# RWKV-7 time mixing: recursion tiles cut to a chunk's own 64 columns, and the value-key outer products on GpSimd

## The chip, the cores and the metric

The kernel runs on one core of a Trainium2 chip. The metric is the device time of one whole execution in microseconds (us). A core has five engines with a queue each: TensorE (PE, matrix products; PEld is its weight load), VectorE (DVE), ScalarE (ACT), GpSimd (POOL) and SyncE (SP, which only starts DMAs here). They meet through semaphores alone. SBUF is the on-chip memory of 128 partitions, PSUM holds the results of TensorE in eight banks of 128 x 512 fp32.

## The reference, cut to what matters

One decoder step of two layers is computed: time mixing (RWKV-7), a dense feed-forward layer, sparse attention, a mixture of experts. The change touches the recursion of time mixing alone. For each of 16 heads a 64 x 64 state S runs over the tokens:

```
def step(S, inp):
    r_t, w_t, k_t, v_t, kk_t, a_t = inp
    sa = jnp.einsum('bhvk,bhk->bhv', S, -kk_t)
    S = S * w_t[:, :, None, :] + sa[..., None] * (kk_t * a_t)[:, :, None, :] + v_t[..., None] * k_t[:, :, None, :]
    return S, jnp.einsum('bhvk,bhk->bhv', S, r_t)
```

It runs over one prompt of 256 tokens, starting from a zero state, and over 8 sample sequences of 4 tokens each, starting from a given state. All is fp32.

## The kernel before, in words

`stage_wkv` does this recursion, and two unrelated pieces of work lie side by side in it.

The prompt is computed in chunks of 64 tokens (`CH`), with matrix products. Two chunks are a tile of 128 tokens, two such tiles with 8 heads each time give four rounds, m = 0 to 3. A round needs, for every head, products of keys with receptances and removal vectors (`fill` on PE, masked out of PSUM by `mask_products` on DVE into the tile `M`), and the inverse of a 64 x 64 triangular matrix per chunk. The inverse is built in five levels, l = 1 to 5, for two sets of four heads, st = 0 and 1: PE multiplies (`residue`), DVE masks the result (`mask_residue`, line 865), PE multiplies twice more (`deepen`), ACT copies both results to SBUF, and so on. Every tile of this is 128 x 128 for a head: the two chunks lie on the diagonal as 64 x 64 blocks, and the rest is masked to zero. After level 5 come `inverse_times` and, in the next round's levels 1 to 3, `read_state` (its result `h1` is added by DVE, line 871), `own_output` (`y2`), `state_map` (`m1`) and `state_add` (`m2`). The states of the chunks are then chained by `state_step` and `state_output`: chunk 1 in round 2, chunks 2 and 3 after the last round, in what is called the tail below.

Results that are not part of the levels go through two PSUM banks in turn (`side`), in a fixed order of uses that `side_uses` lists. A use has to wait until the one two places before has been read out of its bank (`reserve` on PE, released by `free` on DVE or ACT).

The samples are computed on DVE alone: 8 sequences x 16 heads fill the 128 partitions, and the 64 x 64 state of each is a row of 4096 columns, `Ss`. It is worked on in quarters of 1024 columns. A pair is two quarters of one token, x = 0 and 1, so there are 8 pairs. A pair has nine operations k = 0 to 8 for each quarter (lines 831 to 847): four products or sums into the scratch tile `tmp`, named `outer`, three updates of the state, and two reductions over keys (k = 1 and 8, with one input). Operation k = 5 is the outer product of a token's value and key, and k = 6 adds it to the state.

The order on each engine is the order in which the code is written. DVE does in every level: the two `mask_residue`, work for the next round or the last one, and then `PER_LEVEL` = 7 sample operations, which give PE and ACT the time for the rest of the level. The first sample operation waits for 24 small DMAs that spread the samples' vectors (`W.spread`).

GpSimd does nothing in this stage. It makes the masks two stages earlier, in `stage_rwkv_in`.

Of the kernel before, what the change touches and what calls it, by code (L numbers as in the profile page):

```python
# [6 lines left out]
ALU = mybir.AluOpType  # L7
# [5 lines left out]
P = 128  # L13
# [6 lines left out]
HD = 64  # L20
# [181 lines left out]
def stage_rwkv_in(nc, G, R, io, idle):  # L202

    with Scope(nc, "rin") as s:
# [35 lines left out]
        with nc.Block() as block:  # L240
# [39 lines left out]

            @block.sync
# [262 lines left out]
SAMPLE_OPS = 2 * 9 * 2 * DS  # L544
PER_LEVEL = 7


def side_uses():
# [8 lines left out]
    for i in range(8):  # L557
        use(("fill", 0, i))
    use(("abar", 0), ("z", 0))
    for m in range(4):  # L560
        if m:
            use(("h1", m - 1), ("y2", m - 1), ("m1", m - 1, 0), ("m1", m - 1, 1), ("m2", m - 1, 0), ("m2", m - 1, 1))
        if m < 3:
            for i in range(6):
                use(("fill", m + 1, i))
        if m == 2:
            use(("s", 1, 0), ("s", 1, 1))
        if m < 3:
            use(("fill", m + 1, 6), ("fill", m + 1, 7))
# [5 lines left out]
    use(("h1", 3), ("y2", 3), ("m1", 3, 0), ("m1", 3, 1), ("m2", 3, 0), ("m2", 3, 1))  # L575
# [5 lines left out]
def stage_wkv(nc, G, R, W, io, outer):  # L581

    W.y, W.ys = outer.sb("y", [P, 2, D]), outer.sb("y_sample", [P, DS, HD])
    with Scope(nc, "wkv") as s:
# [6 lines left out]
        M, Ss = s.sb("products", [P, 2, 8, 4, P]), s.sb("state_sample", [P, HD, HD])  # L591
# [8 lines left out]
        tile = lambda p: slice(P * p, P * p + P)  # L600
        state = lambda ch: M2[:, 0] if ch == 1 else Sab[:, ch % 2]
# [17 lines left out]
        with nc.Block() as block:  # L619
            @block.tensor  # L620
            def _(pe):
                def fill(m, i):
                    key, p, c, q = ("fill", m, i), m // 2, 4 * (m % 2) + i // 2, i % 2
                    reserve(pe, key)
                    f = slice(HD * q, HD * q + HD)
                    rhs = W.ar[f, c, :, tile(p)]
                    nc.tensor.matmul(side_of(key)[:, 0:256], W.kt[f, c, tile(p)], rhs, start=True, stop=True)
                    nc.tensor.matmul(side_of(key)[:, 256:512], W.bt[f, c, tile(p)], rhs, start=True, stop=True).then_inc(side_mm, 1)
# [9 lines left out]
                def z(m):  # L638
                    key = ("z", m)
                    reserve(pe, key)  # L640
                    emptied(pe, ("fill", m, 6))
                    emptied(pe, ("fill", m, 7))
                    for i in range(8):
                        h = 8 * (m % 2) + i
                        last = nc.tensor.matmul(side_of(key)[:, HD * i:HD * i + HD], M[:, m % 2, i, 0, :],
                                                W.vt[:, m // 2, HD * h:HD * h + HD], start=True, stop=True)
# [106 lines left out]
                for i in range(8):  # L753
                    fill(0, i)
# [2582 lines left out]
```

## Time and profile before

| | us |
|---|---|
| median of 3 runs | 2418.5 (2412.66 to 2420.95) |
| the profiled execution, its own time | 2427.26 |
| span of its profile | 2425.5 |
| DVE busy over the span | 1496.0 (62%) |
| PE busy over the span | 2084.4 (86%) |
| GpSimd busy over the span | 75.2 (3%) |

The profiled execution took 2427.26 us, 8.8 us more than the median of the runs; its span leaves 1.8 us outside. Stages follow one another: a stage ends on all engines before the next begins. The recursion is the stretch from about 240 to 520 us of the span. A share of the whole span says little on it; the rows below are taken from that stretch, and from one earlier stretch in which GpSimd and DVE both work.

### The profile page before, as it was taken

Reading aid. Unit: us, or ns where it says so; the run is one execution under the profiler, and the core shown is the slowest. Engines: PE = TensorE matmul, PEld = TensorE weight load, DVE = VectorE, ACT = ScalarE, POOL = GpSimd, SP = SyncE. Lnnn points to the kernel's source line nnn. Section 1 sums busy time; section 2 is a strip of 40 time slices with the busy share of each in tenths; the row PEclk is TensorE's granted clock in tenths of the full one; section 3 lists DMA queues with packets and bytes.
Section 4 is the critical chain, followed back from the end, with each engine's and each line's share of the span. In section 5 each row is a group of like instructions: output and inputs, shape, how many; then the busy total and the mean of one; then the engine's idle time right before and its main releaser. Section 6 shows DMA issues by size and latency. Waiting matters only on the chain. (4 is left out here: it accounts for less than half of the span.)

```text
span 2425.5 us, 30046 instructions
## 1 busy us (share of the span) xinstructions
PE 2084.4 (86%) x11680; PEld 1686.3 (70%) x11681; DVE 1496.0 (62%) x2086; ACT 1100.6 (45%) x1672; POOL 75.2 (3%) x110
## 2 busy tenths in 40 slices
PE   6976798756999788998975688669999999999997
PEld 4754788755999665555764466558888888888886
DVE  4125899863443205775126555258888888988985
ACT  3113132212343115775125344046777777777773
POOL 4000000000000000000010000000000000000000
PEclk8996789858999898998856798869999999999999
DMA  5100100022544536541011178369999999999992
GB/s 199 70 0 5 44 1 1 1 111 83 168 166 157 184 146 203 208 148 23 16 77 63 56 318 253 105 215 332 361 357 358 366 354 365 355 359 367 352 356 84
DMA packets 291220, 448.00 MB, mean 185 GB/s; under 512 B 41880, under 2 KB 254088, under 8 KB 288626
## 3 DMA queue, kind: packets, MB, share of 16 engines
q1 hardware_dynamic: 287324, 374.61, 45.9%
q0 software_dynamic: 3456, 71.30, 7.2%
q8 instruction: 95, 1.56, 0.3%
q14 instruction: 51, 0.42, 0.1%
q10 hardware_dynamic: 294, 0.11, 0.0%
HBM read 438.53 MB, written 14.85 MB: 187 GB/s over the span
## 5 line engine op out<-in xcount | busy, mean ns | idle before, releaser
L2866 DVE TENSOR_TENSOR moe.w_gate_up_lo<-mw.raw,moe.w_gate_up_hi 128x2048 fp32r<-128x2048 f32 x176 | 402.9, 2290 | 87.7 <-ACT moe.w_gate_up_hi L2809 86.6
L2809 ACT CAST moe.w_gate_up_hi<-mw.raw 128x2048 fp32r<-128x2048 f32 x176 | 337.8, 1920 | 115.6 <-PE moe.b L1120 111.2
L1118 PE MATMUL moe.b<-moe.w_gate_up_hi,moe.x_block_hi 128*128 128x512 f32 x704 | 284.0, 403 | 1.4 <-DVE moe.x_block_lo L2866 1.4
L1120 PE MATMUL moe.b<-moe.w_gate_up_hi,moe.x_block_lo 128*128 128x512 f32 x704 | 276.2, 392 | 0.0
L1119 PE MATMUL moe.b<-moe.w_gate_up_lo,moe.x_block_hi 128*128 128x512 f32 x704 | 275.5, 391 | 0.0
L2866 DVE TENSOR_TENSOR moe.w_down_lo<-mw.raw,moe.w_down_hi 128x2048 fp32r<-128x2048 f32 x88 | 201.3, 2288 | 14.3 <-ACT moe.w_down_hi L2815 14.3
L2815 ACT CAST moe.w_down_hi<-mw.raw 128x2048 fp32r<-128x2048 f32 x88 | 168.3, 1913 | 47.0 <-PE moe.b L1120 45.6
L1542 DVE COPY cmp.rows_t<-cmp.b 64x256 f32<-64x256 f32 (+1 forms) x288 | 114.1, 396 | 69.6 <-PE cmp.b L1507 66.2
L1118 PEld LDWEIGHTS moe.b<-moe.w_gate_up_hi,moe.x_block_hi 128*128 128x128 f32 x704 | 133.2, 189 | 29.7 <-DVE moe.x_block_lo L2866 1.8
L1120 PEld LDWEIGHTS moe.b<-moe.w_gate_up_hi,moe.x_block_lo 128*128 128x128 f32 x704 | 132.9, 189 | 28.5
L1119 PEld LDWEIGHTS moe.b<-moe.w_gate_up_lo,moe.x_block_hi 128*128 128x128 f32 x704 | 133.1, 189 | 27.9
L1118 PE MATMUL moe.b<-moe.w_down_hi,moe.hidden_t_hi 128*128 128x512 f32 x352 | 145.9, 414 | 1.7 <-DVE moe.hidden_t_lo L2866 1.7
L1530 PE MATMUL cmp.b<-cmp.rows_t,cw.w 128*128 128x512 f32 (+1 forms) x288 | 141.3, 578 | 0.3 <-issue 0.3
L1120 PE MATMUL moe.b<-moe.w_down_hi,moe.hidden_t_lo 128*128 128x512 f32 x352 | 138.4, 393 | 0.0
L1119 PE MATMUL moe.b<-moe.w_down_lo,moe.hidden_t_hi 128*128 128x512 f32 x352 | 137.4, 390 | 0.0
L1542 ACT COPY cmp.rows_t<-cmp.b 64x256 f32<-64x256 f32 (+1 forms) x288 | 99.7, 346 | 59.8 <-PE cmp.b L1507 56.9
L1118 PE MATMUL ffn.b<-ffn.xn_hi,ffn.w_hi 128*128 128x288 f32 x352 | 104.9, 298 | 16.6 <-DVE ffn.w_lo L1233 16.6
L1233 DVE TENSOR_TENSOR ffn.w_lo<-ffn.w,ffn.w_hi 128x4096 fp32r<-128x4096 f32 (+1 forms) x17 | 73.0, 4300 | 67.0 <-ACT ffn.w_hi L1207 67.0
L1119 PE MATMUL ffn.b<-ffn.xn_lo,ffn.w_hi 128*128 128x288 f32 x352 | 104.4, 297 | 0.0
L1120 PE MATMUL ffn.b<-ffn.xn_hi,ffn.w_lo 128*128 128x288 f32 x352 | 104.1, 296 | 0.0
L362 PE MATMUL rin.b<-rin.xm,rin.w_rkv 128*128 128x288 f32 x384 | 93.4, 406 | 0.0
L362 PEld LDWEIGHTS rin.b<-rin.xm,rin.w_rkv 128*128 128x128 f32 x384 | 72.9, 190 | 20.4 <-issue 0.4
(583 smaller groups left out, 3943.3 us busy)
## 6 DMA issues: line engine op xcount, KB each, us to landing
mw.raw<-in_moe_w_gate SPq DMA_DIRECT2D x176, 512.0 KB, 5.9
mw.raw<-in_moe_w_up SPq DMA_DIRECT2D x176, 512.0 KB, 7.9
mw.raw<-in_moe_w_down SPq DMA_DIRECT2D x176, 512.0 KB, 6.8
rin.w_rkv<-in_rw_w_rkv SPq DMA_DIRECT2D x3, 4096.0 KB, 17.2
ffn.w<-in_ffn_w_gate SPq DMA_DIRECT2D x11, 1024.0 KB, 5.2
ffn.w<-in_ffn_w_up SPq DMA_DIRECT2D x11, 1024.0 KB, 7.6
ffn.w<-in_ffn_w_down SPq DMA_DIRECT2D x10, 1024.0 KB, 6.9
out_win_kv_sample<-in_state_win_kv SPq DMA_DIRECT2D x1, 8128.0 KB
```

What stands on the lines that cost most here:

```text
L362: last = nc.tensor.matmul(b[:, 0:NT], big[:, (n - 3) % 2, k, P * c:P * c + P], xm[:, n % 2, k, :], start=(k == 0), stop=(k == DC - 1))
L1118: nc.tensor.matmul(out, w_hi, x_hi, start=start, stop=False)
L1119: nc.tensor.matmul(out, w_hi, x_lo, start=False, stop=False)
L1120: return nc.tensor.matmul(out, w_lo, x_hi, start=False, stop=stop)
L1233: nc.vector.tensor_tensor(WL[:, n % 2, 0:size(n)], w, WH[:, n % 2, 0:size(n)], ALU.subtract).then_inc(ready, 1)
L1530: last = nc.tensor.matmul(o, w1[:, x, i].rearrange("p j h -> p (j h)"), XT[:, x, i, :, 0:m], start=(i == 0), stop=(i == PAIRS - 1))
L1542: last = copy(packed[HD * h:HD * h + HD, q], turned_rows[HD * q:HD * q + HD, h])
L2809: nc.scalar.copy(wgu_hi[:, h % 3], raw_gu(t, x)).then_inc(gu_high, 1)
L2815: nc.scalar.copy(wd_hi[:, t % 2], raw_d(t)).then_inc(d_high, 1)
L2866: return nc.vector.tensor_tensor(out, x, high, ALU.subtract)
```

## The change

It has two parts.

First, the tiles of the prompt's recursion hold for each token only the 64 columns of its own chunk: partitions 0 to 63 the first chunk's, 64 to 127 the second's. A product that was one matmul of 128 x 128 becomes two of 64 x 64, in opposite corners of the array (`for r in chunks`). The masks of the second chunk are moved to columns 0 to 63, by four copies on GpSimd two stages earlier. DVE's and ACT's operations on these tiles are half as wide; `mask_products` handles two heads in one operation; `h1` takes two uses of the side banks instead of one, each read by its own DVE operation. The tile `Ss` moves to the other end of SBUF.

Second, the outer product of operation k = 5 is made by GpSimd into four buffers in turn (`vk`), and DVE adds it to the state directly. A pair has eight operations for each quarter, and a level has six sample operations, not seven.

```
-SAMPLE_OPS = 2 * 9 * 2 * DS
-PER_LEVEL = 7
+VK = 4
+SAMPLE_OPS = 2 * 8 * 2 * DS
+PER_LEVEL = 6
...
-            use(("h1", m - 1), ("y2", m - 1), ("m1", m - 1, 0), ("m1", m - 1, 1), ("m2", m - 1, 0), ("m2", m - 1, 1))
+            use(("h1", m - 1, 0), ("h1", m - 1, 1), ("y2", m - 1), ("m1", m - 1, 0), ("m1", m - 1, 1), ("m2", m - 1, 0), ("m2", m - 1, 1))
...
-        tt, T, U = s.sb("inv_t", [P, 2, 8, P]), s.sb("inv", [P, 2, 4, P]), s.sb("u", [P, 2, 4, P])
+        tt, T, U = s.sb("inv_t", [P, 2, 8, CH]), s.sb("inv", [P, 2, 4, CH]), s.sb("u", [P, 2, 4, CH])
...
                 def residue(m, l, st):
                     pe.wait_ge(t_ev, 10 * m + 2 * (l - 1) + st + 1)
                     for h in range(4):
-                        last = nc.tensor.matmul(u_bank[st][:, P * h:P * h + P], M[:, m % 2, 4 * st + h, 2, :], T[:, st, h, :],
-                                                start=True, stop=True)
+                        for r in chunks:
+                            last = nc.tensor.matmul(u_bank[st][r, CH * h:CH * h + CH], M[r, m % 2, 4 * st + h, 2, :],
+                                                    T[r, st, h, :], start=True, stop=True)
                     last.then_inc(u_mm, 1)
...
                 def own_output(m):
                     key = ("y2", m)
                     reserve(pe, key)
                     for i in range(8):
-                        o, h = side_of(key)[:, HD * i:HD * i + HD], 8 * (m % 2) + i
-                        nc.tensor.matmul(o, M[:, m % 2, i, 3, :], Gt[:, i // 2, 1, i % 2, :], start=True, stop=False)
-                        last = nc.tensor.matmul(o, M[:, m % 2, i, 1, :], W.vt[:, m // 2, HD * h:HD * h + HD], start=False, stop=True)
+                        h = 8 * (m % 2) + i
+                        for r in chunks:
+                            nc.tensor.matmul(side_of(key)[r, HD * i:HD * i + HD], M[r, m % 2, i, 3, :],
+                                             Gt[r, i // 2, 1, i % 2, :], start=True, stop=False)
+                        for r in chunks:
+                            last = nc.tensor.matmul(side_of(key)[r, HD * i:HD * i + HD], M[r, m % 2, i, 1, :],
+                                                    W.vt[r, m // 2, HD * h:HD * h + HD], start=False, stop=True)
                     last.then_inc(side_mm, 1)
...
+            @block.gpsimd
+            def _(pool):
+                pool.wait_ge(W.spread, 16 * 6 * DS)
+                for j in range(4 * DS):
+                    pair, x = divmod(j, 2)
+                    t, lo = pair // 2, SQ * (2 * (pair % 2) + x)
+                    if j >= VK:
+                        was = j - VK
+                        pool.wait_ge(sampled, 16 * (was // 2) + 10 + was % 2 + 1)
+                    nc.gpsimd.tensor_tensor(vk[:, j % VK], W.sv[:, 3, t, lo:lo + SQ].unsqueeze(2).to_broadcast([P, SQ, HD]),
+                                            W.sv[:, 2, t, :].unsqueeze(1).to_broadcast([P, SQ, HD]), ALU.mult).then_inc(vk_made, 1)
...
                     elif k == 5:
-                        last = op(o, over_v(W.sv[:, 3, t, vs]), over_k(2, t), ALU.mult)
+                        dve.wait_ge(vk_made, 2 * pair + x + 1)
+                        last = op(S, S, vk[:, (2 * pair + x) % VK], ALU.add)
                     elif k == 6:
-                        last = op(S, S, o, ALU.add)
-                    elif k == 7:
                         last = op(o, S, over_k(0, t), ALU.mult)
...
-                        if m < 3 and l == 4:
-                            mask_products(m + 1, 2)
-                            mask_products(m + 1, 3)
-                            start_inverse(m + 1, 0)
-                        if m < 3 and l == 5:
-                            mask_products(m + 1, 6)
-                            mask_products(m + 1, 7)
-                            start_inverse(m + 1, 1)
+                        if m < 3 and l in (4, 5):
+                            start_inverse(m + 1, l - 4)
                         for n in range(PER_LEVEL):
                             sample(PER_LEVEL * (5 * m + l - 1) + n)
-                        if m < 3 and l == 3:
-                            mask_products(m + 1, 0)
-                            mask_products(m + 1, 1)
-                        if m < 3 and l == 4:
-                            mask_products(m + 1, 4)
-                            mask_products(m + 1, 5)
+                        if m < 3 and l in (3, 4):
+                            mask_products(m + 1, l - 3)
```

On GpSimd, from the end of `stage_rwkv_in` through the stage of the recursion, where before only the barriers of two stages stood (`v_times_k` are the four buffers, `samples_spread` the small DMAs, `sample_ops` DVE's count of sample operations, line 66 the clearing of semaphores):

```order
L282 COPY masks.mask_products<-masks.mask_products 64x4x64 [waits rin.const_step]
L283 COPY masks.level<-masks.level 64x6x64
L284 COPY masks.level<-g.ident 64x64
...
L66 ISA x16
L832 UNCONDITIONAL_BRANCH
L841 TENSOR_TENSOR wkv.v_times_k<-rw.sv 128x1024 [waits rw.samples_spread]
L841 TENSOR_TENSOR wkv.v_times_k<-rw.sv 128x1024 x3
L841 TENSOR_TENSOR wkv.v_times_k<-rw.sv 128x1024 [waits wkv.sample_ops] x12
L626 UNCONDITIONAL_BRANCH
```

Four copies and sixteen products of 1024 columns were added. The first four products start with DVE's first sample operation, each of the others when DVE has added the product four places before it.

On DVE, round 0, level 2 to the mask work of level 4. Before (`outer` is the scratch tile, `u` the residue, `products` the tile `M`, `inv_t` the transposed inverse):

```order
L837 TENSOR_TENSOR wkv.outer<-wkv.sa_sample,rw.sv 128x1024 [waits wkv.sample_ops]
L839 TENSOR_TENSOR wkv.state_sample<-wkv.state_sample,wkv.outer 128x1024 [waits wkv.sample_ops] x2
L841 TENSOR_TENSOR wkv.outer<-rw.sv 128x1024 [waits wkv.sample_ops] x2
L843 TENSOR_TENSOR wkv.state_sample<-wkv.state_sample,wkv.outer 128x1024 [waits wkv.sample_ops] x2
L865 TENSOR_TENSOR wkv.u<-wkv.u,masks.level 128x512 [waits wkv.u_products] x2
L845 TENSOR_TENSOR wkv.outer<-wkv.state_sample,rw.sv 128x1024 [waits wkv.sample_ops] x2
L847 TENSOR_REDUCE rw.y_sample<-wkv.outer 128x16 [waits wkv.sample_ops] x2
L831 TENSOR_TENSOR wkv.outer<-wkv.state_sample,rw.sv 128x1024 [waits wkv.sample_ops] x2
L833 TENSOR_REDUCE wkv.sa_sample<-wkv.outer 128x16 [waits wkv.sample_ops]
L853 TENSOR_TENSOR wkv.products<-wkv.side,masks.mask_products 128x512 [waits wkv.side_products] x2
```

The same place on DVE now:

```order
L868 TENSOR_TENSOR wkv.outer<-wkv.sa_sample,rw.sv 128x1024 [waits wkv.sample_ops] x2
L870 TENSOR_TENSOR wkv.state_sample<-wkv.state_sample,wkv.outer 128x1024 [waits wkv.sample_ops] x2
L873 TENSOR_TENSOR wkv.state_sample<-wkv.state_sample,wkv.v_times_k 128x1024 [waits wkv.v_times_k_made,wkv.sample_ops] x2
L896 TENSOR_TENSOR wkv.u<-wkv.u,masks.level 128x256 [waits wkv.u_products] x2
L875 TENSOR_TENSOR wkv.outer<-wkv.state_sample,rw.sv 128x1024 [waits wkv.sample_ops] x2
L877 TENSOR_REDUCE rw.y_sample<-wkv.outer 128x16 [waits wkv.sample_ops] x2
L862 TENSOR_TENSOR wkv.outer<-wkv.state_sample,rw.sv 128x1024 [waits wkv.sample_ops] x2
L884 TENSOR_TENSOR wkv.products<-wkv.side,masks.mask_products 128x2x256 [waits wkv.side_products] x2
```

The two outer products (line 841 before) have left DVE's queue, the update behind them has a second wait, and the mask operation is half as wide; the two masks of `mask_products` now cover four heads instead of two.

On PE, the end of the last level and the start of the tail. Before (line 684 is `inverse_times`, `g` is the inverse times its right sides, lines 704 and 705 are `own_output`, line 713 is `state_map`):

```order
L684 MATMUL wkv.side<-wkv.a_and_z,wkv.inv_t 128x2x64 [waits wkv.side_free1,wkv.side_free0,wkv.inv_t_copied]
L684 MATMUL wkv.side<-wkv.a_and_z,wkv.inv_t 128x2x64 x3
L695 MATMUL wkv.side<-wkv.products,wkv.g 64x128 [waits wkv.side_free1,wkv.side_free0]
L695 MATMUL wkv.side<-wkv.products,wkv.g 64x128 x7
L704 MATMUL wkv.side<-wkv.g,wkv.products 128x64 [waits wkv.side_free1]
L705 MATMUL wkv.side<-rw.vt,wkv.products 128x64
...
L713 MATMUL wkv.side<-rw.bht,wkv.g 128x128 [waits wkv.side_free0]
```

The same place on PE now:

```order
L706 MATMUL wkv.side<-wkv.a_and_z,wkv.inv_t 64x2x64 [waits wkv.side_free1,wkv.side_free0,wkv.inv_t_copied]
L706 MATMUL wkv.side<-wkv.a_and_z,wkv.inv_t 64x2x64 x7
L719 MATMUL wkv.side<-wkv.products,wkv.g 64x64 [waits wkv.side_free1,wkv.side_free0]
L719 MATMUL wkv.side<-wkv.products,wkv.g 64x64 x15
L729 MATMUL wkv.side<-wkv.g,wkv.products 64x64 [waits wkv.side_free1]
L732 MATMUL wkv.side<-rw.vt,wkv.products 64x64 x2
...
L741 MATMUL wkv.side<-rw.bht,wkv.g 128x128 [waits wkv.side_free0]
```

The places are the same, but `h1` (line 695, now 719) fills both side banks, so the wait in line 729 is now for the bank that holds one half of `h1`, which DVE reads; before it was for a bank that ACT had read.

## Rows read from the trace of the kernel before

**Rows 1.** Stretches: us, busy PE, PEld, DVE, ACT, POOL, granted clock, DMA share, GB/s.

```profile
261.00:490.00 229.00, 190.96 (x1503) 177.88 (x1501) 213.05 (x225) 63.17 (x118) 0.00 (x0) 0.89 0.00 1
...
310.00:320.00 10.00, 9.73 (x92) 9.18 (x91) 9.10 (x10) 2.74 (x5) 0.00 (x0) 1.00 0.01 2
...
412.00:422.00 10.00, 9.62 (x62) 8.47 (x62) 5.53 (x9) 0.00 (x0) 0.00 (x0) 0.54 0.00 0
...
490.00:525.00 35.00, 24.56 (x191) 23.06 (x189) 16.18 (x20) 4.58 (x11) 0.00 (x0) 0.54 0.14 54
```

**Rows 2.** DVE's groups from 242 to 500 us: count, busy us, mean ns, idle before.

```profile
L865 DVE TENSOR_TENSOR wkv.u<-wkv.u,masks.level 128x512 f32<-128x512 f32 x40 | 26.1, 682 | 16.8 <-PE wkv.u L658 16.7
L853 DVE TENSOR_TENSOR wkv.products<-wkv.side,masks.mask_products 128x512 f32<-128x512 f32 x32 | 20.7, 682 | 19.7 <-PE wkv.side L628 19.5
L841 DVE TENSOR_TENSOR wkv.outer<-rw.sv 128x1024 f32<-128x1024 f32 x16 | 18.9, 1215 | 0.0
```

**Rows 3.** DVE in order of time: start, us, what, count, idle before.

```profile
221.33 0.42 DVE L471 TENSOR_TENSOR der.work<-rw.bt,rw.wc 128x256 f32<-128x256 f32 x1
...
226.37 0.41 DVE L472 TENSOR_TENSOR der.work<-rw.kt,rw.wc 128x256 f32<-128x256 f32 x1
...
261.06 2.36 DVE L831 TENSOR_TENSOR wkv.outer<-wkv.state_sample,rw.sv 128x1024 f32<-128x1024 f32 x2 [1.49 <-DMA rw.sv<-der.work]
263.33 2.34 DVE L833 TENSOR_REDUCE wkv.sa_sample<-wkv.outer 128x16 f32<-128x1024 f32 x2
...
268.99 1.28 DVE L865 TENSOR_TENSOR wkv.u<-wkv.u,masks.level 128x512 f32<-128x512 f32 x2
270.19 1.21 DVE L837 TENSOR_TENSOR wkv.outer<-wkv.sa_sample,rw.sv 128x1024 f32<-128x1024 f32 x1
...
291.49 0.69 DVE L860 TENSOR_TENSOR wkv.products<-wkv.products,g.ident 128x512 f32<-128x512 f32 x1
...
292.82 1.21 DVE L833 TENSOR_REDUCE wkv.sa_sample<-wkv.outer 128x16 f32<-128x1024 f32 x1
...
492.79 0.67 DVE L871 TENSOR_TENSOR rw.ar<-rw.ar,wkv.side 128x512 f32<-128x512 f32 x1
```

**Rows 4.** DVE's and PE's waits in round 2, in order of time.

```profile
432.97 2.07 PE L684 MATMUL wkv.side<-wkv.a_and_z,wkv.inv_t 128*128 128x128 f32 x8 [7.17 <-DVE rw.y L898]
...
441.27 0.69 DVE L865 TENSOR_TENSOR wkv.u<-wkv.u,masks.level 128x512 f32<-128x512 f32 x1 [7.75 <-PE wkv.u L658]
```

**Rows 5.** DVE and GpSimd at once, two stages earlier, then each alone.

```profile
26.66 2.28 DVE L296 TENSOR_TENSOR rin.xx<-rin.xn 128x2040 f32<-128x2040 f32 x1
26.71 2.38 POOL L247 TENSOR_SCALAR_AFFINE_SELECT masks.mask_products<-g.blk 128x128 f32<-128x128 f32 x1 [23.93 <-POOLq L66]
...
49.80 4.92 DVE L308 SCALAR_TENSOR_TENSOR rin.xm<-rin.xx,g.pv,rin.xn 128x288 f32<-128x288 f32 x8 [4.57 <-PE rin.b L327]
51.33 0.55 POOL L277 TENSOR_TENSOR masks.level<-g.ident,masks.level 128x128 f32<-128x128 f32 x1
51.96 0.55 POOL L274 TENSOR_TENSOR masks.level<-masks.level,masks.mask_products 128x128 f32<-128x128 f32 x1
...
62.51 3.52 DVE L308 SCALAR_TENSOR_TENSOR rin.xm<-rin.xx,g.pv,rin.xn 128x288 f32<-128x288 f32 x8 [7.79 <-PE rin.b L327]
```

**Rows 6.** GpSimd's instructions of one line: ns min/median/max.

```profile
L247 POOL TENSOR_SCALAR_AFFINE_SELECT masks.mask_products<-g.blk x3: 294/310/2380, 26.7 to 29.5; 128x128 f32<-128x128 f32 x3
```

**Rows 7.** PE in order of time (records), and weight loads of one line, as rows 6.

```profile
315.49 1.09 PE L695 MATMUL wkv.side<-wkv.products,wkv.g 128*64 128x128 f32 x16
412.38 3.31 PE L738 MATMUL wkv.side<-wkv.m 64*64 64x64 f32 x32 [6.47 <-DVE wkv.products L853]
493.52 3.09 PE L713 MATMUL wkv.side<-rw.bht,wkv.g 64*128 64x128 f32 x16 [2.84 <-DVE rw.ar L871]
1261.94 0.90 PE L2327 MATMUL prm.early<-cp.k_cmp,cp.q 64*128 64x16 f32 x8
...
L2327 PEld LDWEIGHTS prm.early<-cp.k_cmp,cp.q x64: 188/188/330, 1261.7 to 1352.9; 64*128 64x128 f32 x64
```

More of the change, by code:

```diff
@@ L555, in use @@
             uses[name] = len(uses)
-    for i in range(8):
-        use(("fill", 0, i))
+    for y in range(2):
+        use(("fill", 0, y, 0), ("fill", 0, y, 1))
     use(("abar", 0), ("z", 0))
@@ L600, in stage_wkv @@
         tile = lambda p: slice(P * p, P * p + P)
+        chunks = tuple(slice(CH * j, CH * j + CH) for j in range(2))
         state = lambda ch: M2[:, 0] if ch == 1 else Sab[:, ch % 2]
@@ L621, in _, with fill @@
             def _(pe):
[L622 to L628, printed above, removed]
+                def fill(m, y):
+                    for q in range(2):
+                        reserve(pe, ("fill", m, y, q))
+                    for n, src in enumerate((W.kt, W.bt)):
+                        for cc in range(2):
+                            for q in range(2):
+                                for j in range(2):
+                                    f, c = slice(HD * q, HD * q + HD), 4 * (m % 2) + 2 * y + cc
+                                    ts = slice(P * (m // 2) + CH * j, P * (m // 2) + CH * j + CH)
+                                    at = 256 * cc + P * n
+                                    o = side_of(("fill", m, y, q))[chunks[j], at:at + P].rearrange("s (a t) -> s a t", a=2)
+                                    last = nc.tensor.matmul(o, src[f, c, ts], W.ar[f, c, :, ts], start=True, stop=True)
+                                if n == 1 and cc == 1:
+                                    last.then_inc(side_mm, 1)
                 def abar(m):
@@ L746, in state_output @@
                         for m in (2 * (ch // 2), 2 * (ch // 2) + 1):
-                            emptied(pe, ("h1", m))
+                            for j in range(2):
+                                emptied(pe, ("h1", m, j))
                         for c in range(DC):
@@ L751, in state_output @@
                         last.then_inc(side_mm, 1)
-                for i in range(8):
-                    fill(0, i)
+                for y in range(2):
+                    fill(0, y)
                 abar(0)
@@ L856, in start_inverse @@
                 def start_inverse(m, st):
                     at = M[:, m % 2, 4 * st:4 * st + 4, 2, :]
-                    emptied(dve, ("fill", m, 4 * st + 2))
-                    emptied(dve, ("fill", m, 4 * st + 3))
-                    step(op(at, at, four(G.ident[:, :]), ALU.add))
-                    op(tt[:, m % 2, 4 * st:4 * st + 4, :], at, four(G.level[:, 0, :]), ALU.mult).then_inc(first, 1)
+                    for q in range(2):
+                        emptied(dve, ("fill", m, st, q))
@@ L898, in state_output @@
                         free(op(y, y, side_of(key)[rows, :].rearrange("t (c v) -> t c v", c=DC), ALU.add), key)
-                for i in range(8):
-                    mask_products(0, i)
-                    if i % 4 == 3:
-                        start_inverse(0, i // 4)
+                for st in range(2):
+                    mask_products(0, st)
+                    start_inverse(0, st)
                 for m in range(4):
```

109 lines of the change are left out of this document (59 added, 50 removed).

## The prediction

> **What bounds the kernel now.** I read the stretches of the stage first, then DVE's groups, then DVE and PE in order of time. From 261 to 490 us DVE is busy 213 of 229 us and PE 191 [rows 1]. DVE is the engine that sets the pace: in front of its sample operations it has no idle time at all, and of its masks only the residue's wait for PE, 16.8 us [rows 2]. The loop starts at 261.06 us, when DVE is let go by the small DMAs that spread the samples' vectors, and ends at 493.46, with the addition of `h1` (492.79 + 0.67) [rows 3]: 232.4 us. In front of it the masks of round 0 are done while those DMAs are under way, so work that gets shorter there only lengthens DVE's wait for them, 1.49 us before [rows 3], and is counted at nothing. The four copies of masks lie two stages earlier, where DVE works beyond 62 us [rows 5]: hidden too. Behind the loop lies the tail, in which PE's products and DVE's additions take turns, at a granted clock of 0.54 of the full one, so mostly at the lower of its two levels, 1.2 GHz [rows 1]. The stages behind start when this one ends, so what the loop and the tail gain or lose is the gain or loss of the kernel.
>
> **DVE's work in the loop.** I count from start to start. An operation of 1024 columns costs 2.27 / 2 = 1.135 us (261.06 to 263.33), one of 512 columns 1.20 / 2 = 0.60 (268.99 to 270.19), one of 256 columns 5.04 / 15 = 0.336 (the first and the last of sixteen, 221.33 to 226.37) [rows 3]. Half the width thus saves 0.264.
>
> - Operation k = 5 goes: 16 x 1.135 = 18.2 us [rows 2, 3].
> - `mask_residue`: 40, of which 38 stand behind 261.06: 38 x 0.264 = 10.0.
> - `mask_products`: 32 operations of 512 columns become 16 as wide. In the loop 24 become 12: 12 x 0.60 = 7.2 [rows 2, 3].
> - `start_inverse`: 8 pairs of operations, 6 in the loop. A pair takes 1.33 us (291.49 to 292.82) and loses twice 0.264: 6 x 0.53 = 3.2 [rows 3].
> - The addition of `h1`: four of 0.60 become eight of 0.336: 0.3 more.
>
> Together 38.3 us less, if nothing else changes.
>
> **GpSimd's work beside it.** Nothing in the trace shows a product of 1024 columns on GpSimd, so its price comes from a stretch where both engines work. A mask instruction of GpSimd, 0.29 to 0.31 us else, took 2.38 us when it started 0.05 us behind a DVE operation with two SBUF inputs that ran 2.28 us [rows 5, 6]. Later eight DVE operations of 288 columns took 4.92 us while GpSimd did products of 128 columns every 0.63 us, and 3.52 us alone: 0.615 instead of 0.44 each, one for one with GpSimd's [rows 5]. The two engines thus exclude each other, instruction by instruction. A GpSimd product of 128 columns cost DVE at least 1.40 us / 7.8 = 0.18 us. It held DVE for at most 0.615 minus the time in which DVE itself reads, 288 x 1.045 ns = 0.30 (the slope from 512 to 1024 columns, 0.535 us): 0.32. Scaled to 1024 columns: 1.44 to 2.56 us. I take 2.15, nearer to the upper end, because of DVE's 0.44 some 0.14 lay outside its reading and hid a part of the hold, and of 1.135 only 0.07 does.
>
> The Trainium skill (SBUF — State Buffer, section "Who interferes with whom") says the same as a rule: a DVE instruction with two SBUF inputs contends with a GpSimd instruction that reads SBUF, and the later one waits for the whole of the other. The trace agrees, with 2.38 us against 0.31. [...]
>
> How often DVE is held follows from the order. Reductions have one SBUF input and the masks read PSUM, so I let them run on. Each of the twelve later products is released when k = 5 of its quarter ends. The first of a pair takes its turn when the second k = 5 ends and holds up k = 6; the second takes its turn behind that k = 6 and holds up the other one. So nearly each holds an operation with two SBUF inputs for its whole length. Where a level ends between k = 5 and k = 6 (pairs 0 and 3), two masks, 0.67 us, run meanwhile, and in pair 3 `h1` too. Of the four at the start, one lies beside the two reductions k = 1. That leaves 12 x 2.15 - 2.3 for the twelve and 2.15 + 2.15 + 1.45 for the four: 29 us of the 38.3 come back. With 1.44 and 2.56 it is 19 and 35; were every hold hidden, nothing, as in the case above where DVE lost nothing.
>
> **PE and ACT.** Two records are one fp32 matmul. In one corner of the array, at a granted clock of 0.54, 32 records of 64 x 64 x 64 take 3.31 us, 0.10 each; at a clock of 1.00, where 128 columns take as long, 16 records of 128 columns in alternate column halves take 1.09, under 0.07 each [rows 1, 7]. In alternate row halves 8 records take 0.90, 0.11 each, though a weight load of theirs takes 0.19 or more [rows 7]. So halves work beside each other. Two opposite corners are not shown; they differ in rows and in columns, so I let them overlap: 0.05 us a record at the lower clock. The chain of a plain level, from a mask to the next residue, is then 5 sets of 16 records, 4 us, under six sample operations of 6.8 us: no wait. In a level with `state_add` it is 6.2 us for that (twice line 713's 3.09 [rows 7]), 6 sets of 0.8 and up to 3.3 for a `fill`: 11 to 14 us at the lower clock, against 7 to 11 us of DVE work with its holds; at the higher clock about half. Before, 16 of 229 us were without DVE work [rows 1], 7.75 of them in round 2, where PE itself had waited 7.17 for DVE to empty a side bank [rows 4]; that chain stays, a bit shorter, and the waits for `mask_products` in level 5 go. I take waits for unchanged: 0, with -6 if the clock stays high and +8 if it stays low. In the tail, where each product has 64 rows, the clock is granted at 0.54 although PE is busy 24.6 of 35 us [rows 1]; so the low end counts. ACT's copies get narrower and were never late.
>
> **The tail.** `own_output` of the last round ran beside sample operations before. Now its first PSUM bank is one that DVE empties with `h1`, behind all sample operations. PE waits there already for `h1` (2.84 us before line 713) [rows 7], so 64 records come on the path: 64 x 0.05 = 3.3 us, less 0.3, since the first half of `h1` frees the bank earlier: +3. Bounds: 1.5 at the higher clock, 6.3 if the corners do not overlap. GpSimd is done by then, and clears its semaphores as before.
>
> **The sum.** -38.3 + 29 + 0 + 3 = -6. The profiled execution took 2427.3 us, so 2421; the median of the runs is 8.8 us below it, 2418.5, so 2412.
>
> **The rivals.**
> - *The holds are hidden.* GpSimd would have to get its turn only beside reductions and masks. For it: a pair has four reductions, 4.5 us, as long as two products; in the first case above DVE kept its turn. Against: in the second GpSimd got its turn after each DVE operation. Half hidden gives -38.3 + 14 + 3 = -21, 2397; all hidden, with shorter chains, -38.3 - 3 + 3, 2380.
> - *PE's chains at the lower clock become the bound (slower).* In `state_add`'s levels and at the end of each round DVE would wait 2 to 4 us, about 8 us in all, beside holds at their upper price (35) and a tail of 6: -38.3 + 35 + 8 + 6 = +11, 2429. It decides when holds, waits and tail exceed 38.3 + 7.3 = 45.6 us, against 32 in the forecast. For it: the clock of the tail. Against: a level has six sample operations and their holds as cover, and chains of one level overlap with the next's.
> - *The corners do not overlap.* Then each set of records costs 1.65 us at the lower clock and `own_output` 6.6: in each later round levels 1, 3 and 5 have 130 to 200 records, 16 to 20 us against 8 to 11 of DVE. Nine such levels, some 10 us each over the forecast: 2502. Against: row halves and column halves do overlap [rows 7].
> - *The outer products save nothing but the tiles do.* That is the forecast itself in its parts: k = 5 alone would be -18.2 + 29 = +11, the narrow tiles -20 + 3.
>
> **How the numbers follow.** Forecast 0.6, with its own range 2403 to 2422 (holds of 19 to 35, rounded, and waits of a few us). Hidden holds 0.17, low clock 0.18, no overlap 0.05. A tenth of the chance lies below 2392 and a tenth above 2432: that is the range. A measurement of this kernel can tell about 0.3%, 7.3 us, from no change: 2411.2 and 2425.8. Of the forecast's 0.6 I put 0.26 below the first, 0.32 between them, 0.02 above; of the low clock's 0.18 0.05 between them. So faster 0.26 + 0.17 = 0.43, same 0.37, slower 0.20.
>
> **What would show it.** In the changed profile: line 896 near 0.42 us and 884 at half its count; k = 6, line 875, and other two-input operations with some at 3 us and over beside a GpSimd product, reductions at 1.21 always; GpSimd products of 2 to 5 us as recorded, waiting included; the loop's start near 261 and its end near 485 to 489; line 729 of the last round behind the last line 904. Wrong would be line 875 at 1.2 us throughout (the first rival), or DVE idle in front of line 896 by more than 25 us in all (the second).

## The result, and the profile after

The changed kernel takes 2386.8 us (median of 4 runs, 2379.6 to 2387.2) against 2415.6 for the kernel before on the same chip: ratio 0.9874, 95% interval 0.9853 to 0.9894, some 30 us less. The forecast was 2412 in a range of 2392 to 2432; the time lies 5 us below the range.

DVE's groups of the changed kernel, 255 to 493 us, in the columns of [rows 2]. 862 is k = 0, 866 k = 2, 875 k = 6, 864 and 877 the two reductions, 896 `mask_residue`, 884 `mask_products`, 892 the second operation of `start_inverse`:

```profile
L875 DVE TENSOR_TENSOR wkv.outer<-wkv.state_sample,rw.sv 128x1024 f32<-128x1024 f32 x16 | 30.2, 1924 | 0.0
L862 DVE TENSOR_TENSOR wkv.outer<-wkv.state_sample,rw.sv 128x1024 f32<-128x1024 f32 x16 | 22.2, 1427 | 7.6 <-DMA rw.sv<-der.work 7.6
L866 DVE TENSOR_TENSOR wkv.state_sample<-wkv.state_sample,rw.sv 128x1024 f32<-128x1024 f32 x16 | 20.1, 1294 | 0.0
L870 DVE TENSOR_TENSOR wkv.state_sample<-wkv.state_sample,wkv.outer 128x1024 f32<-128x1024 f32 x16 | 18.8, 1214 | 0.0
...
L877 DVE TENSOR_REDUCE rw.y_sample<-wkv.outer 128x16 f32<-128x1024 f32 x16 | 18.7, 1204 | 0.0
L896 DVE TENSOR_TENSOR wkv.u<-wkv.u,masks.level 128x256 f32<-128x256 f32 x38 | 14.4, 411 | 6.7 <-PE wkv.u L677 6.6
L884 DVE TENSOR_TENSOR wkv.products<-wkv.side,masks.mask_products 128x512 f32<-128x512 f32 x12 | 7.6, 676 | 0.0
L892 DVE TENSOR_TENSOR wkv.inv_t<-wkv.products,masks.level 128x256 f32<-128x256 f32 x6 | 4.1, 689 | 0.2
```

Operations that nothing holds take 1.214 us (1024 columns, line 870) and 0.41 (256, line 896). What lies above that is the time in which GpSimd holds DVE: 16 x (1.924 + 1.427 + 1.294 - 3 x 1.214) + 6 x (0.689 - 0.41) = 16.0 + 1.7 = 17.7 us. No reduction is longer than usual.

In order of time, DVE and then GpSimd (start, us, line, count, idle before), in pair 1, where GpSimd got its turn at once (306.96), in pair 4, where it did not (377.45), at the longest wait for PE, and at the end of the loop and of the tail (the last line is that of the kernel before):

```profile
306.96 5.77 DVE L875 TENSOR_TENSOR wkv.outer<-wkv.state_sample,rw.sv 128x1024 f32<-128x1024 f32 x2
...
377.45 2.35 DVE L875 TENSOR_TENSOR wkv.outer<-wkv.state_sample,rw.sv 128x1024 f32<-128x1024 f32 x2
379.73 1.27 DVE L884 TENSOR_TENSOR wkv.products<-wkv.side,masks.mask_products 128x512 f32<-128x512 f32 x2
...
382.03 2.01 DVE L892 TENSOR_TENSOR wkv.inv_t<-wkv.products,masks.level 128x256 f32<-128x256 f32 x1
...
411.89 0.89 DVE L896 TENSOR_TENSOR wkv.u<-wkv.u,masks.level 128x256 f32<-128x256 f32 x2 [6.02 <-PE wkv.u L677]
...
462.61 0.73 DVE L904 TENSOR_TENSOR rw.ar<-rw.ar,wkv.side 128x256 f32<-128x256 f32 x2
...
488.49 2.29 DVE L1070 TENSOR_REDUCE rout.stats<-rw.y 128x32 f32<-128x2048 f32 x1 [4.09 <-PEq L626]
...
520.38 2.29 DVE L1047 TENSOR_REDUCE rout.stats<-rw.y 128x32 f32<-128x2048 f32 x1 [4.09 <-PEq L619]
```

```profile
305.99 5.66 POOL L841 TENSOR_TENSOR wkv.v_times_k<-rw.sv 128x1024 f32<-128x1024 f32 x2 [21.19 <-DVE wkv.state_sample L873]
...
376.47 7.28 POOL L841 TENSOR_TENSOR wkv.v_times_k<-rw.sv 128x1024 f32<-128x1024 f32 x2 [17.21 <-DVE wkv.state_sample L873]
```

At 306.96 a pair of k = 6 takes 5.77 us instead of 2.35: two holds of 1.71. In pair 4 GpSimd has been released at 376.47, as early as in pair 1, and still both k = 6 run unheld; GpSimd's two products end at 383.75 (376.47 + 7.28). Reckoned back at 1.90 us each (experiment 2), the first ran beside the masks from 379.73 on; the trace does not show its start by itself. The second costs DVE 1.6 us at 382.03. In pair 2 no operation of DVE is longer than usual.

The loop now runs from 261.10 to 463.34 (462.61 + 0.73), 202.2 us against 232.4. The tail, from there to the next stage's first DVE operation, takes 25.15 us against 26.92 (493.46 to 520.38). In the loop DVE waits 14.7 us for PE before and 7.4 after. These are the two views (who waits for what: us in total, times, longest), first before, then after:

```profile
DVE wkv.u L865 <- PE wkv.u L658: 10.8, 6, 7.8
DVE wkv.products L853 <- PE wkv.side L628: 2.1, 4, 1.3
...
DVE rw.ar L871 <- PE wkv.side L695: 1.0, 3, 0.3
DVE wkv.state L884 <- PE wkv.side L738: 0.8, 2, 0.6
```

```profile
DVE wkv.u L896 <- PE wkv.u L677: 6.6, 3, 6.0
DVE wkv.state L917 <- PE wkv.side L766: 0.8, 2, 0.6
```

The stretches, columns of [rows 1]: the loop and three parts of the tail after, and, in the second fence, the whole tail before:

```profile
261.00:463.00 202.00, 125.40 (x2716) 120.51 (x2716) 194.06 (x204) 45.48 (x115) 46.30 (x16) 0.78 0.01 2
...
463.00:466.50 3.50, 3.44 (x64) 3.44 (x64) 0.34 (x2) 0.00 (x0) 0.00 (x0) 0.50 0.02 5
466.50:472.20 5.70, 5.42 (x54) 5.08 (x50) 0.00 (x0) 2.79 (x7) 0.00 (x0) 0.95 0.00 0
472.20:477.50 5.30, 4.02 (x66) 3.67 (x64) 3.43 (x6) 0.73 (x2) 0.00 (x0) 0.99 0.00 0
```

```profile
493.00:521.00 28.00, 23.88 (x184) 22.51 (x184) 9.25 (x14) 3.99 (x10) 0.00 (x0) 0.50 0.03 9
```

PE is busy 66 us less in the loop (125.4 against 191.6). In the tail it does `own_output` at 1.2 GHz, 3.4 us, and the 11 us behind it at 2.4; before, the whole tail ran at 1.2. So with masks and outer product as counted: -38.3 + 17.7 - 7.3 - 1.8 = -29.7 of the stage's -31.9 us (loop -30.2, tail -1.8, by rounding); some 2 us are not assigned. The two profiled executions lie 40.1 us apart, so 8 us of that are outside this stage; the medians lie some 30 apart.

### The profile page after: what moved, and what is told of

The parts are those of the page before. It is cut to its first block and busy times, and to the rows that moved or that the text cites. A ratio compares the mean times of both kernels' runs of the same rounds, so it can differ in the third digit from the quotient of the medians.

```text
span 2385.4 us, 32955 instructions
## 1 busy us (share of the span) xinstructions
PE 2002.0 (84%) x13120; PEld 1616.1 (68%) x13121; DVE 1469.6 (62%) x2058; ACT 1083.4 (45%) x1672; POOL 122.4 (5%) x130
## 5 line engine op out<-in xcount | busy, mean ns | idle before, releaser
L1141 PEld LDWEIGHTS moe.b<-moe.w_gate_up_hi,moe.x_block_hi 128*128 128x128 f32 x704 | 133.1, 189 | 29.7 <-DVE moe.x_block_lo L2889 1.8
```

Source lines behind the costliest of these rows:

```text
L1141: nc.tensor.matmul(out, w_hi, x_hi, start=start, stop=False)
```

## Experiments

The theory was: GpSimd's holds gave back what the outer products saved, and the narrow tiles bring the gain, by shorter DVE work and by shorter PE pieces. Ratios are to the kernel before, with 95% intervals.

**1. Tiles only.** The sample operations as before the change, nine to a quarter and seven to a level, and no GpSimd part:

```diff
-PER_LEVEL = 6
...
+PER_LEVEL = 7
...
                     elif k == 5:
-                        dve.wait_ge(vk_made, 2 * pair + x + 1)
-                        last = op(S, S, vk[:, (2 * pair + x) % VK], ALU.add)
+                        last = op(o, over_v(W.sv[:, 3, t, vs]), over_k(2, t), ALU.mult)
                     elif k == 6:
+                        last = op(S, S, o, ALU.add)
+                    elif k == 7:
```

> The 64-column tiles alone: VectorE makes the value-key outer products itself again (9 sample operations, 7 a level), and GpSimd has nothing to do in the loop. Theory (what VectorE saved by giving the outer products away, 18.2 us, it lost again beside GpSimd, 17.7 us counted in the trace): as the changed kernel within some 5 us, 2387 us (2382 to 2392), ratio to before 0.988; the k=6 and k=0 operations all at 1.14 to 1.2 us and none held. Rival A (the long operations beside GpSimd are not GpSimd's doing and would stand without it too, so giving the products away did save 18 us): 2405 us, ratio 0.9955. Rival B (the tiles bring only their own VectorE time, 20 us, and the shorter waits came with the outer products): 2395 us, ratio 0.9915.

2382.3 us, 0.9858 (0.9842 to 0.9875): the whole gain. Released as in the change, the outer products on GpSimd add nothing beyond the intervals; rivals A and B fall. The sample operations k = 0 (line 850) and the product ahead of the second reduction (line 864) are at their bare length, and the loop ends at 463.79, where the changed kernel's does:

```profile
L864 DVE TENSOR_TENSOR wkv.outer<-wkv.state_sample,rw.sv 128x1024 f32<-128x1024 f32 x16 | 18.9, 1216 | 0.0
...
L850 DVE TENSOR_TENSOR wkv.outer<-wkv.state_sample,rw.sv 128x1024 f32<-128x1024 f32 x16 | 18.9, 1215 | 7.5 <-DMA rw.sv<-der.work 7.5
```

**2. Products released beside reductions.**

```diff
-                    if j >= VK:
-                        was = j - VK
-                        pool.wait_ge(sampled, 16 * (was // 2) + 10 + was % 2 + 1)
+                    pool.wait_ge(sampled, 16 * (pair - 1) + 14 if pair and x == 0 else 16 * pair + 2 + 2 * (j == 1))
```

> The changed kernel, but GpSimd starts each product only when VectorE has a pair of reductions ahead: after the k=6 operations (the pair's outputs are reduced) for one, after the k=0 operations for the other. In the changed kernel no reduction took over 1.214 us beside GpSimd. Theory (a product costs VectorE only beside an operation with two SBUF inputs): the 17.7 us of longer operations fall to 2 to 5 us, the time to 2373 us (2369 to 2379), ratio to before 0.982. Rival (GpSimd gets its turns from VectorE whatever VectorE runs, or the products outlast the reductions by enough to hold the next operation each time): 16 x 1 us or more stay, 2383 to 2390 us.

2373.2 us, 0.9822 (0.9805 to 0.9839). Fifteen of sixteen products now take 1.90 us beside a reduction and cost DVE nothing. The second one, released beside k = 2, took 2.81 and cost 1.7:

```profile
264.32 2.81 POOL L839 TENSOR_TENSOR wkv.v_times_k<-rw.sv 128x1024 f32<-128x1024 f32 x1 [0.29 <-DVE wkv.sa_sample L862]
278.70 1.90 POOL L839 TENSOR_TENSOR wkv.v_times_k<-rw.sv 128x1024 f32<-128x1024 f32 x1 [11.57 <-DVE wkv.outer L873]
```

```profile
264.16 4.05 DVE L864 TENSOR_TENSOR wkv.state_sample<-wkv.state_sample,rw.sv 128x1024 f32<-128x1024 f32 x2
```

The Trainium skill (SBUF — State Buffer, "Who interferes with whom") says that a reduction never contends with GpSimd on this chip; with reductions at 1.208 us here, the trace agrees.

**3. GpSimd writes without reading.** The value-key term is left out of the states:

```diff
-                    nc.gpsimd.tensor_tensor(vk[:, j % VK], W.sv[:, 3, t, lo:lo + SQ].unsqueeze(2).to_broadcast([P, SQ, HD]),
-                                            W.sv[:, 2, t, :].unsqueeze(1).to_broadcast([P, SQ, HD]), ALU.mult).then_inc(vk_made, 1)
+                    nc.gpsimd.memset(vk[:, j % VK], 0.0).then_inc(vk_made, 1)
```

> The changed kernel, but GpSimd writes zeros into its buffer instead of the product (it reads nothing; the value-key term is left out of the states), released as in the changed kernel. Theory (what holds VectorE is GpSimd's reading of two inputs from SBUF): no VectorE operation of the loop over 1.3 us, 17 us less than the changed kernel, 2370 us (2366 to 2375), ratio to before 0.981. Rival (any GpSimd work in SBUF holds it, its writes too): some 8 to 17 us of long operations stay, 2379 to 2387 us.

2372.4 us, 0.9813 (0.9798 to 0.9827), and the operation that was held most is bare:

```profile
L874 DVE TENSOR_TENSOR wkv.outer<-wkv.state_sample,rw.sv 128x1024 f32<-128x1024 f32 x16 | 18.8, 1214 | 0.0
```

```profile
272.51 0.95 POOL L841 MEMSET wkv.v_times_k<- 128x1024 f32 x1 [9.70 <-DVE wkv.state_sample L872]
```

Writing 1024 columns beside the same operations holds nothing. Together with experiment 2 this shows that a hold needs both: GpSimd reading SBUF, and an operation of DVE with two inputs from SBUF beside it.

**4. Successive matmuls in the same corner.** For lines 667 to 705 (first inverse, residue, both products of `deepen`, `inverse_times`), here one of them:

```diff
-                    for h in range(4):
-                        for r in chunks:
+                    for r in chunks:
+                        for h in range(4):
```

> The changed kernel with the four heads of a piece in an inner loop and the two corners in the outer one, for the first inverse, residue, both deepen products and inverse times: successive matmuls use the same 64x64 corner instead of opposite ones. Theory (opposite corners work at the same time, which halves the PE pieces between two VectorE masks, and this took the 8 us of waits): the pieces take twice as long (a residue of two halves 3.3 us at the lower clock, not 1.66), PE's busy time in the loop goes from 125 to some 185 us, VectorE's waits for PE come back from 8 to some 16 us, 2395 us (2390 to 2400), ratio to before 0.9915. Rival A (the waits went since the masks are shorter and come at other places, whatever PE does): 2387 us as the changed kernel. Rival B (the corners do not work at the same time in the changed kernel either): 2387 us with the PE pieces as long as there.

2393.8 us, 0.9905 (0.9891 to 0.992). The time is as the theory had it, but not by the means that it named: PE's busy time rose to 141.5 us, not 185. PE in order of time at the full clock, the changed kernel first: a set of 16 records follows the other every 0.47 us there, and every 0.53 to 0.58 us here. Here the last records of one set and the first of the next lie mixed (418.88 to 419.05), so the two corners still work at once there; whether that is all that kept the pieces short is not shown.

```profile
415.21 0.63 PE L688 MATMUL wkv.t<-wkv.u,wkv.inv_t 64*64 64x64 f32 x16
415.68 0.63 PE L693 MATMUL wkv.tt<-wkv.inv_t,wkv.u 64*64 64x64 f32 x16
416.14 0.63 PE L688 MATMUL wkv.t<-wkv.u,wkv.inv_t 64*64 64x64 f32 x16
```

```profile
418.35 0.74 PE L688 MATMUL wkv.t<-wkv.u,wkv.inv_t 64*64 64x64 f32 x13
418.88 0.27 PE L693 MATMUL wkv.tt<-wkv.inv_t,wkv.u 64*64 64x64 f32 x1
...
419.46 0.27 PE L688 MATMUL wkv.t<-wkv.u,wkv.inv_t 64*64 64x64 f32 x1
```

DVE's waits for PE rose from 7.4 to 12.4 us, most of it in one place (9.64 us, 6.02 in the changed kernel). There PE was also at the lower clock, 0.51 against 0.72 from 405.5 to 412 us of the changed kernel, so what the order of the corners adds by itself cannot be told apart:

```profile
405.50:415.00 9.50, 9.50 (x108) 8.84 (x108) 0.00 (x0) 2.62 (x5) 0.00 (x0) 0.51 0.01 2
```

```profile
415.03 0.98 DVE L896 TENSOR_TENSOR wkv.u<-wkv.u,masks.level 128x256 f32<-128x256 f32 x2 [9.64 <-PE wkv.u L677]
```

In the profiled run loop and tail (260.22 to 491.57) are only 4.0 us longer; the rest of the 7 lies outside it or between runs, and is left open. So a cleaner test:

**5. Each piece twice.** For the residue and both products of `deepen`:

```diff
-                    for h in range(4):
+                    for h in (0, 1, 2, 3) * 2:
```

> The changed kernel, but PE computes each residue and both deepen products twice (the same matmuls to the same places again), so that a piece between two VectorE masks is about as long as before the change: PE's busy time in the loop from 125 to some 200 us (192 before the change). Theory (VectorE's waits for PE fell from 16 to 8 us since the 64-column pieces are half as long): the waits go back to 14 to 18 us, 2394 us (2390 to 2401), ratio to before 0.991. Rival (the waits fell since the masks now stand at other places among the sample operations; PE's pieces were never late but at one place): 2387 us as the changed kernel, within 3.

2399.1 us, 0.9927 (0.9903 to 0.9951). DVE waits 19.6 us for PE, now at many places, as before the change:

```profile
323.48 0.42 DVE L896 TENSOR_TENSOR wkv.u<-wkv.u,masks.level 128x256 f32<-128x256 f32 x1 [2.47 <-PE wkv.u L677]
...
361.83 0.42 DVE L896 TENSOR_TENSOR wkv.u<-wkv.u,masks.level 128x256 f32<-128x256 f32 x1 [2.52 <-PE wkv.u L677]
```

The rival falls: the length of PE's pieces sets these waits. The time is some 12 us above the changed kernel's, more than the 7 expected, and the waits lie above the 14 to 18 expected. Of the profiled run the loop is 9.4 us longer: 12.2 more of waits and 4 less of holds (13.6 us by the groups); about 1 us is not assigned.

**6. `own_output` first in the last round**, in PE's idle time: in the list of side uses and on PE (with a wait there for `g`),

```diff
-    use(("h1", 3, 0), ("h1", 3, 1), ("y2", 3), ...
+    use(("y2", 3), ("h1", 3, 0), ("h1", 3, 1), ...
...
+                own_output(3)
                 read_state(3)
-                own_output(3)
```

> The changed kernel, but in the last round own_output comes ahead of the addition of h1 (its side bank and its place on PE), in time in which PE waits for VectorE, so that its 3.4 us leave the tail. The loop is as in the changed kernel. [...] Rival (the tail is the sum of its pieces, each as long as in the changed kernel): 21.7 us of tail, 2383 us.

2391.1 us, 0.9892 (0.9875 to 0.9908), by the intervals not to be told from the changed kernel's time. With 3.4 us of PE work less the tail became longer, 26.57 us (460.11 to 486.68) instead of 25.15, so the rival falls. But what I had expected, 23.5 to 26 us of tail and 2387 us, because `state_map` and `state_add` would bring the clock up in `own_output`'s place, falls too. They did not: the clock stayed at 0.50 through the whole tail, as it did before the change, where `state_map` came first as well:

```profile
459.83 3.09 PE L743 MATMUL wkv.side<-rw.bht,wkv.g 64*128 64x128 f32 x16 [7.81 <-DVE rw.ar L906]
```

```profile
460.00:486.00 26.00, 23.70 (x184) 22.26 (x184) 8.27 (x13) 3.99 (x10) 0.00 (x0) 0.50 0.00 1
```

**7. The same, with PE kept busy ahead of the tail**, by seven products into a bank that nothing reads any more:

```diff
                 read_state(3)
+                for i in range(7):
+                    nc.tensor.matmul(u_bank[0][:, 0:512], G.ident[:, :], W.vt[:, 0, 0:512], start=True, stop=True)
```

> The kernel with own_output first in the last round (its tail took 26.57 us at a granted clock of 0.50 throughout, after PE had stood idle for 7.8 us), with 7 matmuls of 128x128 by 128x512 more on PE in that idle time, into a bank that nothing reads any more. Theory (PE comes out of the idle time at 1.2 GHz, and without it at 2.4): the clock stays near 1.0 over state_map and state_add, the tail is 20 to 22.5 us, the time 2385 us (2382 to 2388) where that kernel's was 2391. Rival (the tail's clock has another cause, or the pieces' length does not count there): 26 to 27 us of tail and 2391 us; the 7 matmuls could also outlast the idle time and add 1 to 5 us.

2386.4 us, 0.9878 (0.9856 to 0.99): the interval overlaps that of experiment 6, so the gain is read from the tails in the profiles, 21.24 us (462.76 to 484.00) instead of 26.57. The same 16 records of `state_map` take 1.71 us instead of 3.09:

```profile
455.36 6.28 PE L823 MATMUL wkv.u<-rw.vt,g.ident 128*128 128x512 f32 x14
462.48 1.71 PE L743 MATMUL wkv.side<-rw.bht,wkv.g 64*128 64x128 f32 x16 [0.85 <-DVE rw.ar L908]
```

```profile
464.00:468.00 4.00, 3.72 (x35) 3.41 (x34) 0.00 (x0) 1.87 (x6) 0.00 (x0) 1.00 0.00 0
472.00:480.00 8.00, 7.89 (x91) 7.48 (x89) 5.38 (x8) 0.00 (x0) 0.00 (x0) 0.58 0.01 3
```

So what PE did ahead of the tail sets its clock: with the products in the idle time the first 10 us run at 2.4 GHz, then the clock falls again. The length of the idle time does not decide it alone. In the changed kernel PE had been idle for longer, 10.5 us, and there the clock rose behind `own_output`:

```profile
463.06 0.48 PE L729 MATMUL wkv.side<-wkv.g,wkv.products 64*64 64x64 f32 x4 [10.54 <-DVE rw.ar L904]
```

Why `own_output`, 64 records alternating between two corners, brings the clock up, and `state_map` and `state_add` do not, no run shows.

**8. When does GpSimd get its turn?** Both products of a pair released after k = 3 of the pair before:

```diff
+                    if j >= 2:
+                        pool.wait_ge(sampled, 16 * (pair - 1) + 8)
```

> The changed kernel, but GpSimd's two products of a pair are both released when the k=3 operations of the pair before are done, ahead of three pairs of two-input operations (k=4, 5, 6) and a pair of reductions. Theory A (beside two-input operations GpSimd gets a turn each time, at 1.71 us of VectorE's): 14 products held, 23.9 us, and 4.8 us for the first pair's, 28.7 us in place of 17.7 us, 2398 us (2394 to 2402), ratio to before 0.9925. Theory B (whether it gets a turn is decided by small differences in time; in pairs 2 and 4 of the changed kernel it did not and waited for a reduction or a mask from PSUM): some pairs not held, 10 to 22 us of holds, 2380 to 2391 us, POOL's spans of two products 6.9 us and more in those pairs.

2390.5 us, 0.9891 (0.9873 to 0.9908). Theory A falls, and theory B is borne out: by the groups the holds are 21.3 us, not 28.7, and GpSimd's two products of a pair span anything from 3.94 to 9.06 us:

```profile
273.71 9.06 POOL L840 TENSOR_TENSOR wkv.v_times_k<-rw.sv 128x1024 f32<-128x1024 f32 x2 [8.61 <-DVE wkv.outer L867]
297.90 3.94 POOL L840 TENSOR_TENSOR wkv.v_times_k<-rw.sv 128x1024 f32<-128x1024 f32 x2 [15.13 <-DVE wkv.outer L867]
```

What decides whether GpSimd comes in between two back-to-back DVE operations was not found.

**9 to 11. What follows from it.** On the timed products of experiment 2, first the two gaps that are left to DVE are filled, each alone. `h1` ahead of the last 8 sample operations:

```diff
                 for n in range(20 * PER_LEVEL, SAMPLE_OPS):
+                    if n == SAMPLE_OPS - 8:
+                        read_state(3)
                     sample(n)
-                read_state(3)
```

> The kernel with timed products (2373 us), with the last round's additions of h1 ahead of the last 8 sample operations instead of behind them. Those 8 take 9.1 us and can run while VectorE waits 10.4 us for state_map and state_add in the tail. Theory (PE and ScalarE set the tail's start, from the addition of h1): 9 us less, 2364 us (2361 to 2369), ratio to before 0.9785. Rival (h1 is not there yet at the new place, or the 8 operations end later than state_add and hold up the state step): 2 to 5 us less only, 2368 to 2371 us.

2363.2 us, 0.9782 (0.9758 to 0.9806); of the wait of 10.4 us in the tail 0.61 is left:

```profile
446.94 0.69 DVE L910 TENSOR_TENSOR wkv.state_decayed<-wkv.state,rw.wc 128x512 f32<-128x512 f32 x1 [0.61 <-ACT wkv.m L996]
```

Five sample operations behind `state_output` of round 2 (`EXTRA` is 5, and those behind them are counted on by it):

```diff
                             state_output(1)
+                            for n in range(15 * PER_LEVEL, 15 * PER_LEVEL + EXTRA):
+                                sample(n)
```

> The kernel with timed products (2373 us), with 5 sample operations moved from behind the loop to where VectorE waits 6.4 us for the last round's first residue (behind state_output of round 2). They take 5.7 us. Theory (that wait is PE's chain of inverse times, transposes, z and residue, and VectorE's work there does not lengthen it): 5.7 us less, 2367.5 us (2365 to 2371), ratio to before 0.979. Rival (the same wait comes back behind, since PE then starts each later residue when VectorE has less left to cover it): 2371 to 2374 us.

2365.3 us, 0.9786 (0.9769 to 0.9803); the wait of 6.4 us is down to 0.61:

```profile
399.31 0.89 DVE L895 TENSOR_TENSOR wkv.u<-wkv.u,masks.level 128x256 f32<-128x256 f32 x2 [0.61 <-PE wkv.u L678]
```

And both, with 5 sample operations a level in round 3 so that 8 are left for the end:

```diff
+                        at = PER_LEVEL * (5 * m + l - 1) if m < 3 else 15 * PER_LEVEL + EXTRA + 5 * (l - 1)
+                        for n in range(at, at + (PER_LEVEL if m < 3 else 5)):
...
+                read_state(3)
+                for n in range(15 * PER_LEVEL + EXTRA + 25, SAMPLE_OPS):
```

> Timed products, 5 sample operations in the wait behind state_output of round 2, 5 instead of 6 a level in round 3, and the last additions of h1 ahead of the last 8 sample operations. If the gains add up (2373 with timed products alone, 10 less with the early h1, 8 less with the wait filled): 2356 us (2352 to 2362), ratio to before 0.975. Rival (with 5 operations a level in round 3 the masks wait for PE there, and h1 is late by about 1 us): 2360 to 2364 us.

2357.6 us, 0.9755 (0.9736 to 0.9774), the best of all: 60 us below the kernel before, twice what the change brought. `h1` came 0.94 us late, as the rival had it, at that price only:

```profile
432.64 0.75 DVE L903 TENSOR_TENSOR rw.ar<-rw.ar,wkv.side 128x256 f32<-128x256 f32 x2 [0.94 <-PE wkv.side L720]
```

## Why the prediction was wrong

The direction and the list of parts were right; the gain came out some 24 us larger than the sum (30 against 6). Three steps of the sum failed, all to the same side: the holds (11.3 us too many), the waits for PE taken as unchanged (7.3) and the tail at the clock of before (4.8).

- *DVE's work, -38.3:* right. The widths are as counted (0.411 us for line 896, half the count of 884), and experiment 1, without holds, has the loop 29.7 us shorter with 20 of its own and 7 of waits. The masks ahead of the loop were rightly counted at nothing: DVE's wait for the small DMAs grew from 1.49 to 7.6 us, and the loop's start stayed.
- *The holds, 29: the mechanism right, the size wrong, 17.7.* This is the largest error, and it has two halves. A hold costs 1.71 us, not 2.15: I scaled an operation of 128 columns, and went to the upper side of its bounds. With 1.71 in the place of 2.15 my own count gives some 23 us. The other 5 lie in the step "so nearly each holds an operation": in pairs 2 and 4 GpSimd did not get the turn that I gave it by order of release. The lower bound, 19, still lay above the measured sum. That holds give back the outer products' gain was right (-18.2 + 17.7), as was the last "rival", that the tiles alone do the work; experiment 1 shows it. "k = 5 alone would be +11" was too dark: it is about 0.
- *Waits for PE, 0 with -6 to +8: measured -7.3.* I had the halves of PE's pieces in the working (4 us a level under 6.8 of DVE work) but kept all the waits of before but those for `mask_products`. The trace of before shows 10.8 us in front of the residue's masks, 7.75 in one place and 3 in the rest; the one shrank to 6.02 and the others to 0.6. Experiment 5 brings them back with PE's pieces. A higher clock was not the reason: the loop's mean fell from 0.89 to 0.78.
- *The tail, +3: measured -1.8.* The 3.4 us of `own_output` came on the path, as said, but I kept the clock of before for all behind it, and it rose to 2.4 GHz for 11 us. Experiments 6 and 7 show how much that is worth: with the same work in the tail, 26.57 us at 1.2 GHz throughout and 21.24 with the first 10 us at 2.4. Why `own_output` brings the clock up stays open.
- *The rivals.* The time lies between the two prices of "the holds are hidden", 2397 for half and 2380 for all. That is luck: 17.7 of the 29 us of holds were there, and the waits and the tail, which it took as in the forecast or nearly so, made up the rest. "PE's chains become the bound" was wrong in sign. The corners do overlap, as the forecast let them: a record of `own_output` takes 0.054 us at the lower clock (3.44 / 64, forecast 0.05), and sets of 16 follow one another every 0.47 us at the full clock, 0.03 a record; 32 records in one corner take 2.04 us at 0.99, 0.064 each:

```profile
472.28 2.04 PE L766 MATMUL wkv.side<-wkv.state,wkv.m 64*64 64x64 f32 x32
```

## What to carry to other kernels

Elementwise work given to GpSimd need not be a gain: here a product that reads SBUF cost DVE nothing beside reductions, and up to 1.71 us beside operations with two SBUF inputs. Release it by a semaphore count at which reductions are next, and read the gain from a run without GpSimd at all. When tiles get smaller, count the waits of the pacing engine again, chain by chain, and not only its own work. Before a serial tail look at what TensorE does in the time ahead of it, and at the granted clock in it: here seven useless products ahead of the tail made it 5.3 us shorter.

## What the runs showed of the hardware

- A GpSimd product of 1024 fp32 columns from two SBUF inputs takes 1.90 us beside a DVE reduction and some 2.83 beside two-input operations (two in 5.66), and costs DVE 1.71 us then. The Trainium skill (GPSIMD Engine Reference, "3.1 Elementwise — side-by-side cycle accounting") has 4.5 us for an addition of 2048 fp32 columns; half of that, an estimate, is 2.25. The measured 1.90 for a product of 1024 is shorter.
- Released during DVE's second k = 5, GpSimd came in at once in pairs 1 and 5 (a pair of products in 5.66 us), and in pair 4 (7.28 us), as reckoned above, only two operations later, where a mask read PSUM. Against the Trainium skill (SBUF — State Buffer, "Who interferes with whom"), by which the order of issue decides who blocks, an instruction of GpSimd that waits seems to be passed there by DVE's that start later.
- Behind 7.8 us of idle PE a tail that began with `state_map` ran at 1.2 GHz to its end, though PE was busy 23.7 of 26 us; with 6.3 us of work in that gap the first 10 us of the same pieces ran at 2.4 GHz. Behind 10.5 us of idle PE a tail that began with `own_output` ran at 1.2 GHz for 3.4 us and then at 2.4 for 11.
